# Half-slot gathers in token pairs, the first twelve issued inside the key stage

## The chip, the cores and the metric

The kernel runs on the 8 NeuronCores of one Trainium2 chip as one program. Its time is the device time of the slowest core, in microseconds (us). TensorE is the matmul engine (PE in the profile, PEld its weight loads), VectorE is DVE, ScalarE is ACT, GpSimd is POOL, SyncE is SP.

## What is computed

Two trunk layers of a diffusion backbone over 256 latent tokens and 128 context tokens (D = 1024), in fp32. Each layer has a mixer part and an expert part. The expert part retrieves, for every token, experts out of a table of 16384 for each layer, over 8 heads:

```python
def peer(h, wq, subkeys, u_tab, v_tab):
    ...
        q = (xt @ wq).reshape(t, PEER_HEADS, 2, PEER_DKEY // 2)
        s1 = jnp.einsum('thd,nd->thn', q[:, :, 0], subkeys[0]).astype(jnp.float32)
        s2 = jnp.einsum('thd,nd->thn', q[:, :, 1], subkeys[1]).astype(jnp.float32)
        v1, i1 = lax.top_k(s1, PEER_TOPK)
        v2, i2 = lax.top_k(s2, PEER_TOPK)
        ...
        sc, pos = lax.top_k(cand, PEER_TOPK)
        ids = jnp.take_along_axis(cidx, pos, axis=-1)
        g = jax.nn.softmax(sc, axis=-1).astype(xt.dtype)
        ue = u_tab[ids]
        ve = v_tab[ids]
        a = jax.nn.gelu(jnp.einsum('thkd,td->thk', ue, xt))
        return jnp.einsum('thk,thkd->td', g * a, ve)
```

With 8 heads and the best 16 of each, a token has 128 slots, each of which names one row of u and one row of v, of 1024 floats.

## The kernel before

Cores 0 to 4 work for the latents, cores 5 to 7 for the context. In layer 1 each core needs the result for its own tokens alone, at most 52 (`T_OWN`), and there the expert part goes by gathering the rows of u and v that the slots name. It has three stages, each a block of its own: all engines meet at its end, so a stage starts when the last engine has finished the one before.

**Norm** (`norm`, line 388) leaves the tokens turned, as a high and a low part (`b.hhi`, `b.hlo`), and loads the first four of eight weight units of 1 MB.

**The key stage** (`own_key_scores`, line 1908). Four rounds c, each with two weight units and 16 candidates for four score sets, which are two heads. ScalarE makes the high part of a unit (`high_unit`), VectorE the low part (`low_unit`, line 254), but for the last three units, whose low part GpSimd makes. TensorE multiplies (`query`), turns the queries (`turn`) and scores (`score`). VectorE then takes the best 16 of each set (`best`, lines 1997 to 2009) and the best 16 of the 50 sums that two sets can give (`Choice.sums`, lines 1620 to 1636). When four heads have their sums, `Choice.decide` (lines 1697 to 1722) turns positions into key numbers, `second_keys` (line 1670) multiplies by the second key's numbers, on GpSimd for heads 0 to 3 and on VectorE for heads 4 to 7, and `finish` (lines 1678 to 1683) makes the gates and writes `out`. In the order on VectorE, heads 0 to 3 are decided after round 2 and finished after round 3. After the last `finish`, TensorE turns `out` (`Choice.turn`, line 1648) and ScalarE keeps it (`Choice.keep`, lines 1662 and 1663), with a slot in each partition and a token in each column.

**The gather** (`gather_experts`, line 2426). VectorE makes the expert numbers (lines 2483, 2486), then copies the identity's columns into `row_picks` (line 2487) and clears the weight window (2489). TensorE turns the high and the low part of the tokens back into rows (line 2524), ScalarE keeps them (2476). Then one round for each of the 52 tokens t:

- GpSimd issues an indirect DMA for 128 rows of u (line 2463) and one for 128 rows of v (line 2468), in a ring of 4. The u of token t waits until the product of t - 4 is done, the v until the sum of t - 4 is done. Both stand in one queue.
- TensorE spreads the token's row over all partitions (lines 2535, 2537), two tokens ahead.
- VectorE multiplies it with the u rows and adds up (line 2505). ScalarE takes the gelu (2479). VectorE multiplies by the gate into a column of the window (2497), after the product of the next token.
- TensorE multiplies v by the window, whose other columns are zero, into row t of the sum (line 2549). A round has four matmul records there, and two of each spreading line.

```python
if t >= RING:
    pool.wait_ge(dotted, t - RING + 1)
...
if t >= RING:
    pool.wait_ge(summed, t - RING + 1)
```

Then the gated sum is added to the tokens (lines 2512, 2515) and `final` writes them out.

Of the kernel before, what the change touches and what calls it, by code (L numbers as in the profile page):

```python
# [27 lines left out]
P = 128  # L28
# [38 lines left out]
RAW = 4  # L67
# [1515 lines left out]
class Choice:  # L1583
# [5 lines left out]
    def __init__(self, nc, ctx, b, l, heads):  # L1589
# [14 lines left out]
        self.ge = sb("row_reached", [P, SLOTS, TOPK])  # L1604
        self.eq = sb("column_equal", [P, 2, SLOTS, TOPK])
        self.out = sb("slots", [P, NQ, 3, SLOTS])
        self.e = sb("exps", [P, HH, TOPK])
# [300 lines left out]
def own_key_scores(nc, b, a, l, landed):  # L1908
# [7 lines left out]
    with ExitStack() as ctx:  # L1916
# [11 lines left out]
        choice = Choice(nc, ctx, b, l, DECIDED)  # L1928
        with stage(nc, "keys_in", "k_turned", "k_copied", "high", "split", "split_pool", "multiplied", "q_kept", "q_turned",
                   "qt_kept", "scored", "picked", "dve_done", *Choice.SEMAPHORES, also=landed) as (  # L1930
                keys_in, k_turned, k_copied, high, split, split_pool, multiplied, q_kept, q_turned, qt_kept, scored, picked,
                dve_done, *choice_sems), nc.Block() as block:
            choice.semaphores(*choice_sems)

# [15 lines left out]
            def _(act):  # L1950
# [25 lines left out]
                for n in range(choice.decisions):  # L1976
                    choice.exponentials(act, n)
                choice.keep(act, b)

            @block.gpsimd  # L1980
            def _(pool):
# [3 lines left out]
                for n in range(choice.decisions - 1):  # L1985
                    choice.second_keys(pool, n)

            @block.vector
            def _(dve):
# [21 lines left out]

                for n in range(NORM_AHEAD, 4):
                    low_unit(dve, b, high, multiplied, split, n, ahead=NORM_AHEAD)
                for c in range(N):
# [5 lines left out]
                    if c >= per_decision and c % per_decision == 0:  # L2020
                        choice.decide(dve, b, link, c // per_decision - 1)
                for n in range(choice.decisions - 1):
                    choice.finish(dve, link, n)
                choice.decide(dve, b, link, choice.decisions - 1)
                choice.second_keys(dve, choice.decisions - 1)
                choice.finish(dve, link, choice.decisions - 1)

            @block.tensor
            def _(pe):
# [41 lines left out]
                choice.turn(pe, b)  # L2071
# [354 lines left out]
def gather_experts(nc, b, a, l):  # L2426


    RING = 4
    W = 64  # L2430
    assert T_OWN <= W
    with ExitStack() as ctx:
        sb = lambda n, s, dt=F32: ctx.enter_context(sbuf(nc, n, s, dt))
        ps = lambda n, s: ctx.enter_context(psum(nc, n, s, F32))
        idf = sb("expert_ids_f", [P, T_OWN])
        ids = sb("expert_ids", [P, T_OWN], U32)
        u = sb("u_rows", [P, RING, D])
# [12 lines left out]
        with stage(nc, *names, "numbered", "ids_ready", "cleared", "picks_ready", "turned", "rows_kept", "spread",  # L2450
# [31 lines left out]
            def _(dve):  # L2482
# [17 lines left out]
                for t in range(T_OWN):  # L2500
                    dve.wait_ge(spread, t + 1)
                    dve.wait_ge(u_in[t % RING], 16 * (t // RING + 1))
                    if t:
                        dve.wait_ge(dotted, t)
# [219 lines left out]
```

## Time and profile before

| | us |
|---|---|
| median of 3 runs (2046.59 to 2054.67) | 2047.38 |
| the profiled execution, its own time | 2042.59 |
| its span on the slowest core, core 7 | 2040.8 |
| spans of the 8 cores | 2022.5 to 2040.8 |
| PE busy (share of the span) | 1685.1 (83%) |
| DVE busy | 1380.7 (68%) |
| ACT busy | 837.9 (41%) |
| POOL busy | 283.9 (14%) |

Shares are averages over stages that have different limits, so the stage in question is read by stretches and by its order of time. Times in a trace count from the start of the core's span. The line number of an operation is that of the code above. The gather has 104 indirect transfers, 54.53 MB in the queue of GpSimd.

### The profile page before, as it was taken

Reading aid. Unit: us, or ns where it says so; the run is one execution under the profiler, and the core shown is the slowest. Engines: PE = TensorE matmul, PEld = TensorE weight load, DVE = VectorE, ACT = ScalarE, POOL = GpSimd, SP = SyncE. Lnnn points to the kernel's source line nnn. Section 1 sums busy time; section 2 is a strip of 40 time slices with the busy share of each in tenths; the row PEclk is TensorE's granted clock in tenths of the full one; section 3 lists DMA queues with packets and bytes.
Section 4 is the critical chain, followed back from the end, with each engine's and each line's share of the span. In section 5 each row is a group of like instructions: output and inputs, shape, how many; then the busy total and the mean of one; then the engine's idle time right before and its main releaser. Section 6 shows DMA issues by size and latency. Waiting matters only on the chain. (4 is left out here: it accounts for less than half of the span.)

```text
span 2040.8 us, 24812 instructions; the slowest of 8 cores (2022.5 to 2040.8 us)
## 1 busy us (share of the span) xinstructions
PE 1685.1 (83%) x8860; PEld 1365.5 (67%) x8860; DVE 1380.7 (68%) x2343; ACT 837.9 (41%) x1250; POOL 283.9 (14%) x250
## 2 busy tenths in 40 slices
PE   2688877977885759999999999999989668637996
PEld 2466665766845649999999999999867556423332
DVE  5478654883898757777777777777656557594343
ACT  1222453423317964444455544455354356411000
POOL 0360020001500000000000000000023110135553
PEclk7799877997897879999999999999989969777998
DMA  9897324975620599999898888899176149407996
GB/s 260 199 290 232 92 94 136 311 254 93 148 93 1 149 203 255 248 242 242 207 211 217 210 211 210 210 211 215 54 227 206 48 155 310 167 0 223 319 338 205
DMA packets 264411, 392.74 MB, mean 192 GB/s; under 512 B 23937, under 2 KB 173729, under 8 KB 264161
## 3 DMA queue, kind: packets, MB, share of 16 engines
q1 hardware_dynamic: 215249, 319.27, 58.7%
q0 software_dynamic: 16400, 56.16, 8.7%
q10 hardware_dynamic: 32640, 15.74, 3.4%
q8 instruction: 71, 1.16, 0.3%
q14 instruction: 51, 0.42, 0.1%
HBM read 371.43 MB, written 21.71 MB: 193 GB/s over the span
## 5 line engine op out<-in xcount | busy, mean ns | idle before, releaser
L230 PE MATMUL ps_act<-h_hi,u_hi 128*128 128x256 f32 x1024 | 290.9, 284 | 18.3 <-DVE u_lo L2355 18.3
L244 ACT ACTIVATE w_high<-w_raw 128x2048 fp32r<-128x2048 f32 x93 | 177.7, 1914 | 284.6 <-PE proj_acc L232 154.8
L231 PE MATMUL ps_act<-h_lo,u_hi 128*128 128x256 f32 x1024 | 291.0, 284 | 0.0
L232 PE MATMUL ps_act<-h_hi,u_lo 128*128 128x256 f32 x1024 | 291.0, 284 | 0.0
L254 DVE TENSOR_TENSOR w_low<-w_raw,w_high 128x2048 fp32r<-128x2048 f32 x86 | 203.9, 2377 | 69.0 <-PE proj_acc L232 34.6
L230 PEld LDWEIGHTS ps_act<-h_hi,u_hi 128*128 128x128 f32 x1024 | 197.5, 193 | 23.6 <-DVE u_lo L2355 18.7
L2374 DVE TENSOR_TENSOR v_lo<-gates_tile,v_hi 128x1024 fp32r<-128x1024 f32 x128 | 156.9, 1225 | 80.6 <-ACT v_hi L2335 80.5
L254 POOL TENSOR_TENSOR w_low<-w_raw,w_high 128x2048 fp32r<-128x2048 f32 x7 | 33.7, 4815 | 1261.8 <-ACT w_high L244 1261.8
L230 PE MATMUL expert_acc<-v_hi,w_hi 128*128 128x512 f32 x512 | 200.9, 392 | 0.2 <-DVE v_lo L2374 0.2
L231 PEld LDWEIGHTS ps_act<-h_lo,u_hi 128*128 128x128 f32 x1024 | 197.6, 193 | 4.9
L231 PE MATMUL expert_acc<-v_lo,w_hi 128*128 128x512 f32 x512 | 200.7, 392 | 0.0
L232 PE MATMUL expert_acc<-v_hi,w_lo 128*128 128x512 f32 x512 | 199.2, 389 | 0.0
L232 PEld LDWEIGHTS ps_act<-h_hi,u_lo 128*128 128x128 f32 x1024 | 197.4, 193 | 0.0
L2350 DVE STREAM_TRANSPOSE gates_tile<-gates_tile 128x1024 f32<-128x1024 f32 x128 | 158.4, 1239 | 11.9 <-PEq L2120 9.1
L230 PE MATMUL proj_acc<-w_high,h_hi 128*128 128x512 f32 x296 | 123.5, 417 | 52.0 <-DVE w_low L254 35.0
L2355 DVE TENSOR_TENSOR u_lo<-gates_tile,u_hi 128x1024 fp32r<-128x1024 f32 x128 | 156.7, 1225 | 1.3 <-ACT u_hi L2312 1.0
L2312 ACT ACTIVATE u_hi<-gates_tile 128x1024 fp32r<-128x1024 f32 x128 | 134.8, 1053 | 5.1 <-DVE gates_tile L2350 5.0
L2335 ACT ACTIVATE v_hi<-gates_tile 128x1024 fp32r<-128x1024 f32 x128 | 135.4, 1058 | 2.5 <-issue 0.6
L2505 DVE CUSTOM_DVE_ANT_0 products<-u_rows,ps_token 128x1024 f32<-128x1024 f32 x52 | 63.5, 1222 | 107.5 <-DMA u_rows<-peer_u_in,expert_ids 104.7
L2327 ACT ACTIVATE w_hi<-gates_tile 128x256 fp32r<-128x256 f32 x128 | 53.4, 417 | 189.8 <-PE expert_acc L232 186.3
L232 PE MATMUL proj_acc<-w_high,h_lo 128*128 128x512 f32 x296 | 120.7, 408 | 0.0
L231 PE MATMUL proj_acc<-w_low,h_hi 128*128 128x512 f32 x296 | 120.4, 407 | 0.0
(367 smaller groups left out, 3396.2 us busy)
## 6 DMA issues: line engine op xcount, KB each, us to landing
w_raw<-w_in_in SPq DMA_DIRECT2D x64, 1024.0 KB, 9.3
gates_tile<-peer_u_in SPq DMA_DIRECT2D x512, 128.0 KB, 6.2
gates_tile<-peer_v_in SPq DMA_DIRECT2D x128, 512.0 KB, 6.9
late_rows<-w_mod_in SPq DMA_DIRECT2D x32, 512.0 KB
next_rows<-w_mod_in SPq DMA_DIRECT2D x32, 512.0 KB
gates_tile<-gate_scratch ACTq DMA_DIRECT2D x120, 128.0 KB, 6.7
w_raw<-w_branch_in SPq DMA_DIRECT2D x12, 1024.0 KB, 7.9
proj<-w_mod_in SPq DMA_DIRECT2D x16, 512.0 KB, 7.8
```

Of the source, the lines that this page charges most:

```text
L230: pe.matmul(out, ah, bh, start=first, stop=False, skip_group_check=True)
L231: pe.matmul(out, ah, bl, start=False, stop=False, skip_group_check=True)
L232: return pe.matmul(out, al, bh, start=False, stop=last, skip_group_check=True)
L244: act.activation(b.whi[:, n % b.spl, :], b.wraw[:, raw, :], ACT.Copy).then_inc(high, 1)
L254: dve.tensor_tensor(b.wlo[:, n % b.low_spl, :], b.wraw[:, (n + first) % RAW, :], b.whi[:, n % b.spl, :].bitcast(F32), ALU.subtract).then_i ...
L2312: act.activation(uhi[:, e % 2, :], u_t[:, e % 2, :], ACT.Copy).then_inc(u_high, 1)
L2327: act.activation(whi[:, e % 2, :], wt[:, e % 2, :], ACT.Copy).then_inc(w_high, 1)
L2335: act.activation(vhi[:, e % 2, :], v[:, e % ROW_RING, :], ACT.Copy).then_inc(v_high, 1)
L2350: dve.transpose(u_t[:, e % 2, :].rearrange("p (k m c) -> p m k c", m=4, c=32), u[:, e % ROW_RING, :].rearrange("p (m k c) -> p m k c", m=4 ...
L2355: dve.tensor_tensor(ulo[:, e % 2, :], u_t[:, e % 2, :], uhi[:, e % 2, :].bitcast(F32), ALU.subtract)\
L2374: dve.tensor_tensor(vlo[:, e % 2, :], v[:, e % ROW_RING, :], vhi[:, e % 2, :].bitcast(F32), ALU.subtract).then_inc(v_low, 1)
L2505: dve.tensor_tensor_reduce(prod[:, :], u[:, t % RING, :], xb[:, t % 2].rearrange("p c n -> p (c n)"), 1.0, 0.0, ALU.mult, ALU.add, accum_o ...
```

## The change

In layer 1 the 128 slots of a token are parted in two halves, heads 0 to 3 and heads 4 to 7. One indirect DMA fetches the 64 rows of a half for two tokens, so 26 pairs times 2 halves give 52 rounds. All rounds of the first half come ahead of those of the second. Partitions 0 to 63 hold the even token of a pair, 64 to 127 the odd one.

Heads 0 to 3 are decided after round 1 and finished and numbered after round 2 of the key stage. ScalarE writes each slot twice, TensorE turns, ScalarE takes the even tokens for the lower and the odd ones for the upper partitions. As soon as the first half's indices are there, GpSimd issues the u and v transfers of the first six rounds, inside the key stage. The rings have 6 places each: weight units that have been used (`wraw`), and the x tiles and gates that layer 1 no longer needs. The turning of the token rows, the picks and the clearing of the window move into the key stage.

```diff
+PAIRS = T_OWN // 2
+HALVES = 2
+HALF = SLOTS // HALVES
+GATHERS = HALVES * PAIRS
+GATHER_RING = 6
+WINDOW = 64
+@contextmanager
+def gather_buffers(nc, b):
+    free = [b.wraw[:, i // 2, i % 2 * D:i % 2 * D + D] for i in range(2 * RAW)]
+    free += [b.x[:, 0, :], b.x[:, 1, :], b.gate[0][:, 0, :], b.gate[0][:, 1, :]]
+    b.u_ring, b.v_ring = free[:GATHER_RING], free[GATHER_RING:]
...
+def gather_rows(pool, b, a, l, q, dotted, summed, u_in, v_in):
+    slot = q % GATHER_RING
+    index = bass.IndirectOffsetOnAxis(ap=b.ids[:, q // PAIRS, q % PAIRS:q % PAIRS + 1], axis=0)
+    if q >= GATHER_RING:
+        pool.wait_ge(dotted, q - GATHER_RING + 1)
+    pool.indirect_dma_start(out=b.u_ring[slot], out_offset=None, in_=a["peer_u"].rearrange("l n d -> (l n) d"),
+                            in_offset=index).then_inc(u_in[slot], 16)
+    if q >= GATHER_RING:
+        pool.wait_ge(summed, q - GATHER_RING + 1)
+    pool.indirect_dma_start(out=b.v_ring[slot], out_offset=None, in_=a["peer_v"].rearrange("l n d -> (l n) d"),
+                            in_offset=index).then_inc(v_in[slot], 16)
```

In the key stage, on ScalarE, GpSimd, VectorE and TensorE in turn:

```diff
+                    if c == per_decision:
+                        choice.exponentials(act, 0)
+                def keep_half(i):
+                    act.wait_ge(numbered, i + 1)
+                    for k, src in enumerate((choice.out[:, 0, 0, half(i)], choice.ids[:, half(i)])):
+                        last = act.activation(twice[:, i, k, :, :], src.unsqueeze(1).to_broadcast([P, 2, HALF]), ACT.Copy)
+                    last.then_inc(doubled, 1)
+                    act.wait_ge(half_turned, i + 1)
+                    for parity in range(2):
+                        rows = slice(64 * parity, 64 * parity + 64)
+                        src = pt[rows, i, 0:2 * P].rearrange("p (k t n) -> p k t n", k=2, n=2)[:, :, 0:PAIRS, parity]
+                        act.activation(b.pair_gates[rows, i, :], src[:, 0, :], ACT.Copy)
+                        last = act.activation(b.ids[rows, i, :], src[:, 1, :], ACT.Copy)
+                    last.then_inc(ids_in, 1)
+                keep_half(0)
+                for i, r in enumerate((b.rows_hi, b.rows_lo)):
+                    act.wait_ge(rows_turned, i + 1)
+                    act.activation(r[:, :], acc[:, :, :].rearrange("p c n -> p (c n)"), ACT.Copy).then_inc(rows_kept, 1)
+                for n in range(1, choice.decisions):
                     choice.exponentials(act, n)
-                choice.keep(act, b)
+                keep_half(1)
...
+                pool.wait_ge(split, 2 * N - len(by_pool) - NORM_AHEAD)
+                pool.wait_ge(split_pool, len(by_pool))
+                pool.wait_ge(ids_in, 1)
+                for q in range(GATHER_RING):
+                    gather_rows(pool, b, a, l, q, None, None, u_in, v_in)
...
+                def number(i):
+                    dve.wait_ge(choice.ready, i + 1)
+                    link(dve.scalar_tensor_tensor(choice.off[:, 0:HALF], choice.out[:, 0, 1, half(i)], float(NK),
+                                                  choice.out[:, 0, 2, half(i)], ALU.mult, ALU.add))
+                    dve.tensor_scalar(choice.ids[:, half(i)], choice.off[:, 0:HALF], float(l * N_EXPERTS), None, ALU.add)\
+                        .then_inc(numbered, 1)
...
                 for n in range(NORM_AHEAD, 4):
                     low_unit(dve, b, high, multiplied, split, n, ahead=NORM_AHEAD)
+                dve.tensor_copy(b.pick[:, :, :, :].rearrange("p t h n -> p (t h) n"),
+                                b.ident[:, 0:T_OWN].unsqueeze(2).to_broadcast([P, T_OWN, HALF])).then_inc(prepared, 1)
...
-                    if c >= per_decision and c % per_decision == 0:
-                        choice.decide(dve, b, link, c // per_decision - 1)
-                for n in range(choice.decisions - 1):
-                    choice.finish(dve, link, n)
-                choice.decide(dve, b, link, choice.decisions - 1)
-                choice.second_keys(dve, choice.decisions - 1)
-                choice.finish(dve, link, choice.decisions - 1)
+                    if c == per_decision - 1:
+                        choice.decide(dve, b, link, 0)
+                    if c == per_decision:
+                        choice.finish(dve, link, 0)
+                        number(0)
+                choice.decide(dve, b, link, 1)
+                choice.second_keys(dve, 1)
+                choice.finish(dve, link, 1)
+                number(1)
...
-                choice.turn(pe, b)
+                turn_half(0)
+                pe.wait_ge(q_kept, N)
+                for i, h in enumerate((b.hhi, b.hlo)):
+                    if i:
+                        pe.wait_ge(rows_kept, i)
+                    for k in range(KD):
+                        last = pe.transpose(acc[:, k // 4, (k % 4) * P:(k % 4) * P + P], h[:, k, 0:P].bitcast(F32),
+                                            b.ident)
+                    last.then_inc(rows_turned, 1)
+                turn_half(1)
```

The rounds of the gather keep their form, with q for t, a ring of 6 and the window's two columns W - 1 and W. The column that is not the slot's own token's is multiplied by zero (`parity`):

```diff
-                for t in range(T_OWN):
+                for q in range(GATHER_RING, GATHERS):
+                    gather_rows(pool, b, a, l, q, dotted, summed, u_in, v_in)
...
-                    dve.tensor_tensor(wd[:, t % RING, W - 1:W], act_out[:, t:t + 1], b.slots[:, 0, t:t + 1],
-                                      ALU.mult).then_inc(weighed, 1)
+                    dve.tensor_scalar(b.window[:, q % GATHER_RING, W - 1:W + 1], b.parity[:, :], act_out[:, q:q + 1],
+                                      gates[:, q:q + 1], ALU.mult, ALU.mult).then_inc(weighed, 1)
...
-                        last = pe.matmul(acc[0:W, c, :], wd[:, t % RING, W - 1 - t:2 * W - 1 - t],
-                                         v[:, t % RING, c * 512:c * 512 + 512], start=(t == 0), stop=(t == T_OWN - 1),
-                                         skip_group_check=True)
+                        last = pe.matmul(acc[0:W, c, :], b.window[:, slot, W - 1 - t:2 * W - 1 - t],
+                                         b.v_ring[slot][:, c * 512:c * 512 + 512], start=(q == 0),
+                                         stop=(q == GATHERS - 1), skip_group_check=True)
```

## Rows read from the trace of the kernel before

**Rows 1.** List of the cores: span of each, mean granted TensorE clock.

```profile
core 2: 2040.0 us, clock 0.916
...
core 7: 2040.8 us, clock 0.907
```

**Rows 2.** Stretches of core 7: length, PE, PEld, DVE, ACT, POOL, PEclk, DMA share, GB/s.

```profile
1815.00:1830.00 15.00, 0.00 (x0) 0.00 (x0) 14.35 (x71) 0.26 (x1) 2.34 (x1) 0.50 0.00 1
1830.00:1845.00 15.00, 0.97 (x4) 0.60 (x5) 12.32 (x32) 1.02 (x3) 0.00 (x0) 0.50 0.00 0
1860.00:2000.00 140.00, 129.94 (x343) 48.97 (x342) 55.97 (x129) 8.73 (x43) 79.54 (x85) 0.99 0.97 322
2000.00:2020.00 20.00, 16.32 (x40) 5.78 (x38) 6.51 (x15) 1.02 (x5) 8.99 (x10) 0.91 0.88 271
```

**Rows 3.** Timeline of VectorE in the key stage: start us, us, line, operation.

```profile
1779.85 0.89 DVE L1997 MAX8 best_keys<-ps_s 128x8 f32<-128x128 f32 x4 [1.70 <-PE ps_s L2056]
...
1791.24 5.07 DVE L1620 TENSOR_TENSOR sums<-best_keys 128x32 f32<-128x32 f32 x8
...
1803.90 0.73 DVE L1620 TENSOR_TENSOR sums<-best_keys 128x32 f32<-128x32 f32 x8
...
1815.26 0.23 DVE L1697 TENSOR_TENSOR exps<-best_sums 128x64 f32<-128x64 f32 x1
...
1822.44 0.89 DVE L1997 MAX8 best_keys<-ps_s 128x8 f32<-128x128 f32 x4
...
1830.75 0.22 DVE L1678 TENSOR_REDUCE gate_stats<-exps 128x4 f32<-128x64 f32 x1
...
1832.61 0.22 DVE L1697 TENSOR_TENSOR exps<-best_sums 128x64 f32<-128x64 f32 x1
```

**Rows 4.** Timeline of all engines, end of the key stage and start of the gather.

```profile
1842.92 0.90 PE L1648 MATMUL ps_slots<-cst,slots 128*128 128x128 f32 x3 [31.11 <-DVE slots L1683]
1843.86 0.49 ACT L1662 ACTIVATE slots_t<-ps_slots 128x384 f32<-128x384 f32 x1 [10.74 <-PE ps_slots L1648]
...
1844.93 1.94 PE L2524 MATMUL ps_rows<-cst,h_hi 128*128 128x128 f32 x8 [1.11 <-PEq L1932]
...
1845.29 3.62 DVE L2487 CAST row_picks<-cst 128x6656 fp32r<-128x6656 f32 x1
1845.66 4.17 POOL L2463 DMA_INDIRECT u_rows<-peer_u_in,expert_ids  x1 [20.94 <-DVE expert_ids L2486]
...
1850.10 0.94 POOL L2468 DMA_INDIRECT v_rows<-peer_v_in,expert_ids  x1 [0.27 <-issue]
...
1851.07 0.79 PE L2535 MATMUL ps_token<-h_rows_hi,row_picks 128*128 128x512 f32 x1 [1.11 <-ACT h_rows_lo L2476]
...
1851.66 0.63 PE L2537 MATMUL ps_token<-h_rows_lo,row_picks 128*128 128x512 f32 x1
...
1858.28 3.19 PE L2549 MATMUL expert_acc<-v_rows,weight_window 128*64 128x512 f32 x4 [1.33 <-DVE weight_window L2497]
```

**Rows 5.** Tile of the u rows (first row), then timeline of TensorE's last sums.

```profile
L2505 DVE CUSTOM_DVE_ANT_0 products<-u_rows,ps_token x52: 1220/1222/1223, 1854.5 to 2023.3; 128x1024 f32<-128x1024 f32 x52
...
2009.15 3.54 PE L2549 MATMUL expert_acc<-v_rows,weight_window 128*64 128x512 f32 x4 [2.76 <-DVE weight_window L2497]
...
2020.20 1.93 PE L2549 MATMUL expert_acc<-v_rows,weight_window 128*64 128x512 f32 x4
...
2023.19 5.36 PE L2549 MATMUL expert_acc<-v_rows,weight_window 128*64 128x512 f32 x12
```

**Rows 6.** Timeline of the gather: a descriptor writing and a weighing beside it.

```profile
2016.44 0.94 POOL L2468 DMA_INDIRECT v_rows<-peer_v_in,expert_ids  x1 [1.34 <-PE expert_acc L2549]
...
2016.54 0.15 DVE L2497 TENSOR_TENSOR weight_window<-gelu_out,slots_t 128x1 f32<-128x1 f32 x1
```

**Rows 7.** Tile of the v rows: time from issue to landing.

```profile
DMA to landing us min/median/max: 5.0/7.6/12.0
```

More of the change, by code:

```diff
@@ L2423, in _, with gather_experts @@
                     add(s)
[L2426 to L2431, printed above, removed]
+def gather_experts(nc, b, a, l, u_in, v_in):
+    W = WINDOW
+    assert T_OWN <= W and T_OWN % 2 == 0
     with ExitStack() as ctx:
@@ L2445, in gather_experts @@
+        act_out = sb("gelu_out", [P, GATHERS])
         gx = sb("gated_sum", [P, D])
-        pr = ps("ps_rows", [P, 2, 512])
         xb = ps("ps_token", [P, 2, 2, 512])
         acc = ps("expert_acc", [P, 2, 512])
-        names = [f"{x}_in{i}" for x in "uv" for i in range(RING)]
-        with stage(nc, *names, "numbered", "ids_ready", "cleared", "picks_ready", "turned", "rows_kept", "spread",
-                   "dotted", "gelu_done", "weighed", "summed", "gated", "added") as (
-                *in_sems, numbered, ids_ready, cleared, picks_ready, turned, rows_kept, spread, dotted, gelu_done,
-                weighed, summed, gated, added), nc.Block() as block:
-            u_in, v_in = in_sems[:RING], in_sems[RING:]
+        gates = b.pair_gates[:, :, :].rearrange("p h j -> p (h j)")
@@ L2518, in _, with spread_pair @@
             def _(pe):
-                for i, h in enumerate((b.hhi, b.hlo)):
-                    if i:
-                        pe.wait_ge(rows_kept, i)
-                    for k in range(KD):
-                        last = pe.transpose(pr[:, k // 4, (k % 4) * P:(k % 4) * P + P], h[:, k, 0:P].bitcast(F32), b.ident)
-                    last.then_inc(turned, 1)
-                pe.wait_ge(rows_kept, 2)
-                pe.wait_ge(picks_ready, 1)
-                def spread_token(t):
-                    if t >= 2:
-                        pe.wait_ge(dotted, t - 1)
+                def spread_pair(q):
+                    if q >= 2:
+                        pe.wait_ge(dotted, q - 1)
+                    pick = b.pick[:, q % PAIRS, :, :].rearrange("p h n -> p (h n)")
@@ L2538, in spread_token @@
                                          skip_group_check=True)
                     last.then_inc(spread, 1)
-                spread_token(0)
-                spread_token(1)
-                for t in range(T_OWN):
-                    if t + 2 < T_OWN:
-                        spread_token(t + 2)
-                    pe.wait_ge(weighed, t + 1)
-                    pe.wait_ge(v_in[t % RING], 16 * (t // RING + 1))
+                spread_pair(0)
+                spread_pair(1)
+                for q in range(GATHERS):
+                    slot, t = q % GATHER_RING, 2 * (q % PAIRS)
+                    if q + 2 < GATHERS:
+                        spread_pair(q + 2)
+                    pe.wait_ge(weighed, q + 1)
+                    pe.wait_ge(v_in[slot], 16 * (q // GATHER_RING + 1))
```

135 lines of the change are left out of this document (69 added, 66 removed).

## Prediction

> **What bounds the kernel now.** I read the list of cores first [rows 1]: core 7 is the slowest and core 2 is 0.8 us behind it, so a gain counts only if every core gets it. All eight run the code that is changed. The table of stretches comes next [rows 2]. From 1815 to 1845 us the DMA engines carry nothing and VectorE is busy for 14.35 and 12.32 of 15 us: the end of the key stage is a chain on VectorE. From 1860 to 2000 us the picture is turned round: the DMA share is 0.97 at 322 GB/s, and VectorE is busy for 40% (55.97 of 140 us). TensorE is busy for 129.94 of 140 us, so it is close behind the DMA. The timelines fill this in.
>
> VectorE in the key stage [rows 3]: heads 0 to 3 are complete at 1815.26 us, when their decision begins; it takes 7.18 us. A round of 16 candidates and sums takes 8.31 us (1822.44 to 1830.75), finishing a half 1.86 us. The last result is there when TensorE turns it, at 1842.9 us [rows 4].
>
> The start of the gather [rows 4]: 2.0 us after that result the next stage starts (1844.93), the first descriptors are written from 1845.66, TensorE turns the token rows until 1851.07, the first product starts at 1854.5 [rows 5] and the first sum with v rows at 1858.28. The 52 tokens end with a group of three sums at 2023.19, which takes 5.36 us [rows 5]: 2028.55. What follows (12 us of closing work) isn't touched.
>
> From 1858.28 to 2028.55 are 170.3 us, 3.27 us a token. Two floors lie under this [rows 2, 5]. A transfer is 128 rows of 4 KB, 0.524 MB; at 322 GB/s that is 1.63 us a transfer, 3.26 us a token. Where all data are there, TensorE goes from 2020.20 to 2023.19: 2.99 us a token. So the gather is DMA-bound, by 0.27 us a token only.
>
> **The change, part by part.**
>
> *Bytes and instructions of the gather.* 26 pairs times 2 halves are 52 rounds of 128 rows for u and for v, as 52 tokens were: the same 104 transfers, products, spreads and sums, in the same shapes. The weighing has 2 columns in place of 1 and stays near its 0.15 us [rows 6]. Cost: zero, hidden by VectorE's 60% of idle time; uncovered it would be 52 times some 0.02 us.
>
> *Decision of heads 0 to 3 a round earlier.* Its 7.18 us only change places with a round of 8.31 us; the sum of the chain is the same. GpSimd's last weight split, which it could meet, ends before it. Zero.
>
> *Clearing and picks in the key stage.* The picks shrink from 128x6656 in 3.62 us [rows 4] to 128x3328, 1.81 us, against 1.70 us in which VectorE waits for the first scores [rows 3]: 0.1 to 0.2 us. The window (768 columns against 512 in 0.48 us) and the parity columns lie in the wait for the first weight unit. With that cover gone they would cost 1 us.
>
> *Numbering* adds two operations on 128x64 for each half. Such an operation takes 0.22 to 0.23 us [rows 3]: 0.45 us for a half, 0.9 us on VectorE's chain. The chain ends at 1842.9 + 1.1 = 1844.0.
>
> *From the last result to the indices* there were three turns in 0.90 us and two copies, the 128x384 one in 0.49 us [rows 4]. Now: two doublings on ScalarE (0.3 us each, as 128x128 is a third of that copy and something of it is fixed), two turns (0.6), four small copies (0.9). With hand-overs 2.4 us, to 1846.4; the stage's end brings the new block to 1846.7, which is 1.8 us later than now. Bounds: 1845.5 to 1848.
>
> *The 12 transfers.* The first half is numbered at 1815.3 - 8.3 + 7.2 + 8.3 + 1.9 + 0.4 + 0.2 = 1825.0; 2.4 us later the indices are there, and GpSimd, whose other work is done, writes descriptors at 1.21 us each (0.94 and a gap of 0.27 [rows 4]): 12 take 14.5 us, to 1841.9. The first took 4.17 us, beside the 3.62 us cast [rows 4]; if that is its own price the last ends at 1845.2, still ahead of the stage's end, which waits for GpSimd too. So neither value is on the path. Behind GpSimd in this block waits nothing else. SP has no work here but clearing semaphores, and its loads are done. The transfers take 12 times 1.63 = 19.5 us from 1828.4, to 1848: nearly all land before they are wanted.
>
> *Turning the token rows* (two sets of eight turns, 1.94 us a set on TensorE [rows 4], and two copies of 128x1024 on ScalarE, some 1 us each by the length) goes under VectorE's last round, where TensorE is idle [rows 2]. The second exponential stands behind the copies on ScalarE; they end near 1833.5, and it is asked for at 1833.3 and wanted at 1841. Zero.
>
> *The head of the gather.* The block begins with spreads at the low clock (0.79 us for the first of four matmuls, then 0.63 us each, of which a part overlaps [rows 4]): first spread at +2.0, product to +3.3, second product to +5.1, weighed, first sum at +5.3 us. That is 1852.0 in place of 1858.28: 6.3 us.
>
> *The body.* TensorE's floor: 1852.0 + 49 x 2.99 + 1.3 (its first sum takes 3.19 us [rows 4] at the low clock, not 1.93 [rows 5]) + 5.36 = 2005.2. The DMA's floor: the next v rows may be asked for when the first sum is done, 1855.2; from 1856.1, with the descriptors, 91 transfers of 1.628 us end at 2004.3; what a landing takes beyond its own transfer (5.0 - 1.6 us, by the shortest of them [rows 7]) and the last sum of 1.93 us give 2009.6. The DMA's is the later one. The two are within 5 us, so irregular arrivals cost something: 1 us is taken, which gives 2010.5, **18 us** less than 2028.55. The ring of 6 helps here, as a late transfer is covered by six rounds and no longer by four. A part of the present loss is of this sort: after an idle of 2.76 us TensorE fell to its lower level and its sum took 3.54 us in place of 1.93 [rows 5].
>
> One estimate stands beside this and carries nothing above. The Trainium skill (DMA: Bandwidth & Descriptors, Anatomy of one DMA — SWDGE (gpsimd) path) gives about 2 us and 436 GB/s for such a transfer, 1.2 us of moving; by that only TensorE's floor would be left, 23 us less. The trace disagrees: 322 GB/s at a share of 0.97.
>
> All this is against the profiled execution, 2042.59 us with a span of 2040.8 us; the median of the runs is 4.8 us above it. The difference is carried over: 2047.4 - 18 = **2029.4 us**.
>
> **The rivals.**
>
> *1. Descriptors hold VectorE up.* The eight additions beside GpSimd's weight splits took 5.07 us in place of 0.73 us [rows 3], so the two engines do lock each other out of something. If each of the 12 descriptor writings holds one VectorE operation for its 0.94 us, the chain and all behind it are 11.3 us later: gain 7 us, 2040.7. Against it: a weighing with two inputs ran in 0.15 us fully inside a descriptor writing of 0.94 us [rows 6]. The Trainium skill (SBUF — State Buffer, Who interferes with whom) says that a VectorE instruction with two SBUF inputs contends with a GpSimd instruction that reads SBUF. By that rule the decision of the second half would meet the writings if they count as reading; the trace shows no delay in the weighing. Chance 0.08.
>
> *2. Only the head moves.* The rounds keep 3.31 us (168.8 us between the first and last product, over 51) although 12 transfers are ahead: 1852.0 + 51 x 3.31 + 1.9 = 2022.7, 2041.5 us in all. For it: a refill can only be asked for as fast as TensorE frees buffers, and u and v share GpSimd's order, so that a late sum holds back a u. Against it: the eight transfers of the present ring keep the DMA at 0.97. Chance 0.10.
>
> *3. The early issue fails.* If the indices come only at the end of the key stage (ScalarE's queue, or GpSimd held out by VectorE), the 12 writings run from 1844.0 to 1858.5 and the stage ends there. First sum 1864.1, next v rows from 1868.2, 148.2 us of transfers, 3.4 and 1.9: 2021.7, or 2040.6 in all. Nothing in the order of the queues asks for it. Chance 0.04.
>
> *4. Slower: the transfers lose rate.* With 12 in flight, and rows of two tokens in one transfer, the row reads could lose bandwidth. From 2000 to 2020 us the rate was 271 GB/s at a share of 0.88 [rows 2]. Held throughout, 91 transfers take 1.93 us each, 176 us: the last sum ends at 2037.6, 9 us later than now, 2056.4. It decides from 286 GB/s down, where the 18.9 us of the sum are gone; over 0.5% slower needs less than 269. For it: TensorE and the DMA are so close that nothing absorbs it. Against: the bytes per row and the size of a transfer stay, and over 140 us the mean is 322 GB/s. Chance 0.06.
>
> **How the numbers follow.** The forecast has 0.72; the other cases have the rest. A measurement of this kernel can tell about 0.5%, 10 us, from no change. Its own range is 2021 (TensorE's floor, and a stage that ends a microsecond earlier, with the spread of a median) to 2036 (a ragged DMA). Rivals 1 to 3 lie at 2040.6 to 2041.5 and most of their weight is taken in with a high end of 2042. Faster by over 0.5% (below 2037): 0.72 and a half of rivals 1 and 2, less some for a forecast that misses its own range: 0.78. Within 0.5%: 0.17. Slower: 0.05.
>
> **What would show it.** Right: the descriptor writings of 12 transfers from about 1827 to 1842 us by the old clock, 0.94 us each; DMA share from there on; the second decision still some 7.2 us; the first sum 6 us earlier against the old trace; rounds of about 3.1 us; the last sum near 2010 us. Wrong: decision operations longer beside the writings (rival 1); a DMA share of 0.97 with rounds of 3.3 us or a rate under 300 GB/s (rivals 2, 4); writings after the last numbering (rival 3); the stage's end held by GpSimd.

## The result, and the profile after

The changed kernel takes 2044.16 us (median of 20 runs, 2033.7 to 2150.08), the kernel before 2053.25 us in the 20 runs beside them. The ratio of the two is 0.9954, with a 95% interval of 0.9937 to 0.9971. On 2047.4 us this is a gain of 5.9 to 12.9 us, where 18 were forecast. In some executions of either kernel the cores run at a lower clock and take longer: they are in the medians of 20 runs and are left out of every ratio. Of the 14.8 us between the forecast and 2044.16 us, 5.9 are in the kernel before itself. The changed kernel was timed once more beside the kernel before on another chip (the fifth experiment): 0.9922 (0.9892 to 0.9952), a gain of 9.8 to 22 us. The forecast's ratio is 2029.4 / 2047.4 = 0.9912: the first interval excludes it and the second does not; both hold a gain of 9.8 to 12.9 us.

The profiled execution took 2034.65 us. Its list of the cores answers to [rows 1]:

```profile
core 0: 2009.4 us, clock 0.901
core 1: 2033.0 us, clock 0.901
core 2: 2021.7 us, clock 0.896
...
core 7: 2011.5 us, clock 0.911
```

Core 1 is the slowest now. It came late into layer 1: the cores end their last norm at different times, up to 23 us apart in this trace, in code that is not changed. So the two traces are compared by stages, as a mean over the 8 cores. The points are the start of the first candidate, the start of the last finishing reduction, the start of the first product, the start of the last sum, and the end of the span:

| us, mean of 8 cores | key stage | to the first product | body | tail | all |
|---|---|---|---|---|---|
| before | 61.8 | 12.3 | 172.6 | 13.0 | 259.7 |
| changed | 63.0 | 9.5 | 161.7 | 12.7 | 246.9 |
| changed, another chip | 62.7 | 8.6 | 162.8 | 12.4 | 246.5 |
| the forecast, for core 7 | +0.65 | 6.4 | 161.2 | as before | 18.1 less |

The stages give 12.8 us in the mean of the cores, which lies at the upper end of the interval of the measured gain. The body is what was forecast. The way to the first product is not.

VectorE in the key stage of core 1, as [rows 3], with start, duration, line and operation:

```profile
1785.66 1.89 DVE L2099 CAST row_picks<-cst 128x3328 fp32r<-128x3328 f32 x1
1787.83 0.89 DVE L2069 MAX8 best_keys<-ps_s 128x8 f32<-128x128 f32 x4 [0.28 <-PE ps_s L2145]
...
1799.28 5.09 DVE L1621 TENSOR_TENSOR sums<-best_keys 128x32 f32<-128x32 f32 x8
...
1815.00 0.22 DVE L1698 TENSOR_TENSOR exps<-best_sums 128x64 f32<-128x64 f32 x1
...
1822.18 0.89 DVE L2069 MAX8 best_keys<-ps_s 128x8 f32<-128x128 f32 x4
...
1832.74 0.20 DVE L2089 TENSOR_SCALAR slot_ids<-best_column 128x64 f32<-128x64 f32 x1
...
1838.10 0.79 DVE L1621 TENSOR_TENSOR sums<-best_keys 128x32 f32<-128x32 f32 x8
```

The picks are cast in 1.89 us, heads 0 to 3 are decided from 1815.00, a round ahead, and the first half is numbered at 1832.74. The second group shows the transfers: GpSimd writes the twelve descriptors as soon as the indices are there (start, duration, idle time before and what ended it):

```profile
1835.70 1.05 POOL L1940 DMA_INDIRECT w_raw<-peer_u_in,expert_ids  x1 [11.24 <-ACT expert_ids L2036]
1837.02 0.94 POOL L1944 DMA_INDIRECT w_raw<-peer_v_in,expert_ids  x1 [0.27 <-issue]
...
1844.33 1.13 POOL L1944 DMA_INDIRECT x<-peer_v_in,expert_ids  x1 [0.27 <-issue]
```

The first takes 1.05 us, not 4.17 as in [rows 4], where a cast of 3.62 us ran beside it. In experiment 2 the first writing stands at the gather's start, as in the kernel before, with no cast beside it, and takes 1.05 us too: so the long one goes with the cast. All engines at the stage's end, core 1, as [rows 4]:

```profile
1849.42 1.09 POOL L1944 DMA_INDIRECT gates<-peer_v_in,expert_ids  x1 [0.27 <-issue]
...
1850.34 1.22 DVE L1684 TENSOR_REDUCE slots<-column_equal 128x64 f32<-128x1024 f32 x1
...
1853.74 0.17 ACT L2036 ACTIVATE expert_ids<-ps_qt 64x26 uint32<-64x26 f32 x1
1859.90 1.28 ACT L2562 ACT_TABLE_LOAD   x1 [5.99 <-PEq L1975]
...
1859.94 0.77 PE L2600 MATMUL ps_token<-h_rows_hi,row_picks 128*128 128x512 f32 x1 [6.61 <-PEq L1975]
...
1862.03 1.22 DVE L2580 CUSTOM_DVE_ANT_0 products<-w_raw,ps_token 128x1024 f32<-128x1024 f32 x1 [9.98 <-PE ps_token L2602]
...
1863.53 0.94 POOL L1940 DMA_INDIRECT w_raw<-peer_u_in,expert_ids  x1 [13.02 <-DVE dots L2580]
...
1865.22 1.93 PE L2615 MATMUL expert_acc<-w_raw,weight_window 128*64 128x512 f32 x4 [0.43 <-DVE weight_window L2571]
```

GpSimd's last descriptors are written at 1850.51 and the last indices are there at 1853.91. Nothing is left to do, and yet ScalarE and TensorE start the next block at 1859.90 and 1859.94, six microseconds later, released by nothing but the block's own beginning (PEq). The table of stretches (length, PE, PEld, DVE, ACT, POOL, PEclk, DMA share, GB/s) tells what ends in between:

```profile
1837.00:1850.00 13.00, 1.97 (x8) 1.57 (x8) 12.38 (x52) 1.32 (x3) 10.28 (x11) 0.50 0.94 313
1850.00:1859.00 9.00, 0.69 (x2) 0.29 (x2) 1.91 (x5) 1.04 (x6) 0.51 (x1) 0.50 0.75 248
1859.00:1863.00 4.00, 3.06 (x7) 2.48 (x8) 0.97 (x1) 1.28 (x1) 0.00 (x0) 0.50 0.00 0
1870.00:2000.00 130.00, 125.99 (x338) 47.98 (x338) 60.45 (x126) 8.52 (x42) 78.60 (x84) 1.00 0.98 336
```

The transfers issued early carry 313 GB/s until 1850 and still run until about 1859: then the share falls to 0.00, and the block begins. From the last indices to the first spread it takes 2.8 to 6.0 us on the eight cores of this trace, and on each of them the last packet of the early transfers ends 1.1 to 1.3 us before that spread. In the gather, the fourth row, the share is 0.98 at 336 GB/s and TensorE is busy for 125.99 of 130 us. The row of the u products and TensorE's last sums answer to [rows 5]:

```profile
L2580 DVE CUSTOM_DVE_ANT_0 products<-w_raw,ps_token x52: 1220/1222/1223, 1862.0 to 2016.0; 128x1024 f32<-128x1024 f32 x52
```

```profile
2012.86 1.93 PE L2615 MATMUL expert_acc<-w_raw,weight_window 128*64 128x512 f32 x4
...
2015.85 1.93 PE L2615 MATMUL expert_acc<-w_raw,weight_window 128*64 128x512 f32 x4
...
2017.62 3.60 PE L2615 MATMUL expert_acc<-x,weight_window 128*64 128x512 f32 x8
```

52 products in 154.0 us, 3.02 us a round against 3.31 before. The last sums follow each other in 2.99 us as they did.

### The profile page after: what moved, and what is told of

Same layout as the page of the kernel before. It is cut to its first block and busy times, and to the rows that moved or that the text cites. A ratio compares the mean times of both kernels' runs of the same rounds, so it can differ in the third digit from the quotient of the medians.

```text
span 2033.0 us, 24833 instructions; the slowest of 8 cores (2009.4 to 2033.0 us)
## 1 busy us (share of the span) xinstructions
PE 1698.0 (84%) x8861; PEld 1382.2 (68%) x8861; DVE 1389.1 (68%) x2348; ACT 838.9 (41%) x1260; POOL 276.1 (14%) x250
## 5 line engine op out<-in xcount | busy, mean ns | idle before, releaser
L230 PEld LDWEIGHTS ps_act<-h_hi,u_hi 128*128 128x128 f32 x1024 | 198.2, 194 | 23.0 <-DVE u_lo L2464 18.1
L230 PE MATMUL proj_acc<-w_high,h_hi 128*128 128x512 f32 x296 | 128.1, 433 | 47.3 <-DVE w_low L254 30.4
L231 PE MATMUL proj_acc<-w_low,h_hi 128*128 128x512 f32 x296 | 126.1, 426 | 0.0
L2580 DVE CUSTOM_DVE_ANT_0 products<-w_raw,ps_token 128x1024 f32<-128x1024 f32 x52 | 63.5, 1222 | 90.8 <-PE ps_token L2602 75.6
L232 PE MATMUL proj_acc<-w_high,h_lo 128*128 128x512 f32 x296 | 125.5, 424 | 0.0
```

What stands on the lines that cost most here:

```text
L230: pe.matmul(out, ah, bh, start=first, stop=False, skip_group_check=True)
L231: pe.matmul(out, ah, bl, start=False, stop=False, skip_group_check=True)
L232: return pe.matmul(out, al, bh, start=False, stop=last, skip_group_check=True)
L2580: dve.tensor_tensor_reduce(prod[:, :], b.u_ring[slot], xb[:, q % 2].rearrange("p c n -> p (c n)"), 1.0, 0.0, ALU.mult, ALU.add, accum_out= ...
```

## The experiments

The four stage means of each run stand in the order of the table above: key stage, to the first product, body, tail. Theory A at the start (theory 1 in what was expected): the end of the key stage's block waits until the transfers that GpSimd issued inside it have landed, and this costs 2.8 to 6.0 us on the cores of the trace; the body's gain is the head start's and the larger ring's together. Rival B: the ring of 6 alone makes the body shorter. Rival C: the transfers issued early hold up the engines of the key stage. Rival D, after the first results: the body is now bound by TensorE and no longer by the DMA. Edits are against the changed kernel where nothing else is said. Experiments 1 to 4 shared a chip, 5 to 8 another, 9 to 11 a third.

**1. The key stage's block ends without GpSimd's drain.** All barriers stay, and the gather waits for each landing as before.

```diff
-                *choice_sems), nc.Block() as block:
+                *choice_sems), nc.Block(no_gpsimd_drain=True) as block:
```

> The changed kernel, but the key stage ends with a plain barrier: GpSimd no longer drains its own outstanding transfers there. In the changed kernel the first spread of the gather starts 2.9 to 6.0 us (mean 3.9) after the last indices are there, and 0.6 to 1.5 us after the twelfth transfer has landed. Theory 1 (the stage's end waits until GpSimd's twelve transfers have landed): the wait falls to 0.3 us, from the last result to the first product it takes 5.8 us in place of 9.5 (mean of the cores), the first product to the last sum stays at 162 us, and the kernel is 3.5 to 4 us faster than the changed one. Rival (the end waits for something else, such as code or another engine's queue): still 9.5 us and no change. Second rival (the wait goes, but the gather is bound by its transfers anyway): 5.8 us, but the first product to the last sum grows to 165 us, and the kernel gains nothing.

Measured: 2031.42 us, ratio 0.9933 (0.9911 to 0.9955). Stage means 62.7, 6.0, 161.8, 12.5: the way to the first product is 3.5 us shorter than in the changed kernel and the same on all eight cores. Core 7, all engines:

```profile
1841.13 1.10 POOL L1944 DMA_INDIRECT gates<-peer_v_in,expert_ids  x1 [0.27 <-issue]
...
1842.05 1.22 DVE L1684 TENSOR_REDUCE slots<-column_equal 128x64 f32<-128x1024 f32 x1
...
1845.44 0.17 ACT L2036 ACTIVATE expert_ids<-ps_qt 64x26 uint32<-64x26 f32 x1
1845.94 1.28 ACT L2562 ACT_TABLE_LOAD   x1 [0.33 <-PEq L1975]
...
1848.07 1.22 DVE L2580 CUSTOM_DVE_ANT_0 products<-w_raw,ps_token 128x1024 f32<-128x1024 f32 x1 [4.31 <-PE ps_token L2602]
```

The last indices are there at 1845.61 and the next block's first instruction starts 0.33 us later. The stretches around it and in the gather:

```profile
1842.00:1847.00 5.00, 1.70 (x5) 1.15 (x6) 1.66 (x4) 2.09 (x7) 0.23 (x1) 0.50 0.88 354
1847.00:1850.00 3.00, 3.00 (x9) 2.20 (x8) 1.45 (x3) 0.43 (x2) 0.43 (x1) 0.50 0.00 0
1850.00:1855.00 5.00, 4.84 (x14) 2.04 (x13) 3.24 (x7) 0.41 (x2) 1.77 (x3) 0.94 0.35 105
1860.00:1990.00 130.00, 122.79 (x328) 46.45 (x327) 58.98 (x123) 8.32 (x41) 76.40 (x83) 1.00 0.99 328
```

The transfers still run at the stage's end and end by 1847, behind the new block's start: the wait is gone, not the transfers. Theory A holds. After that the DMA engines stand idle, with a share of 0.35 from 1850 to 1855, as the next requests wait for buffers.

**2. No early issue.** Everything else of the change stays.

```diff
-                for q in range(GATHER_RING):
-                    gather_rows(pool, b, a, l, q, None, None, u_in, v_in)
...
-                for q in range(GATHER_RING, GATHERS):
+                for q in range(GATHERS):
```

> The changed kernel without the early issue: all 104 transfers are issued in the gather stage, the rest as changed (half-slots, ring of 6, rows turned early). If the head start of twelve transfers carries the gain of the body: no traffic at the end of the key stage, 9 us from the last result to the first product (the first transfer takes at least 5 us to land), and 171 us from the first product to the last sum, against 161.7 with the early issue and 172.6 before; the kernel is then 10 us slower than the changed one and near the one before. Rival (the ring of 6 carries it): 164 to 166 us. If the early writings also slow VectorE in the key stage, its 63.0 us from the first candidates to the last result fall to 62.3.

Measured: 2048.22 us, ratio 1.0015 (0.9995 to 1.0036). Stage means 62.4, 9.5, 171.4, 12.6. Core 0 in stretches, the end of the key stage and the first transfers:

```profile
1820.00:1842.00 22.00, 4.65 (x20) 3.86 (x20) 20.10 (x85) 3.85 (x11) 0.00 (x0) 0.50 0.00 1
1842.00:1848.00 6.00, 4.13 (x10) 2.48 (x8) 0.00 (x0) 1.81 (x5) 3.16 (x4) 0.50 0.33 74
```

The DMA engines are idle until the gather begins, and the body is within 1.2 us of before. The early issue carries 9.7 of the 10.9 us that the body gained. In the sum of the stages 3.8 of the 12.8 us stay without it, 2.7 of them ahead of the first product; the time of the slowest core shows none of this (1.0015, and 0.9995 at the least, where 3.8 us would be 0.998). The key stage is 0.3 to 0.6 us shorter than with the early issue: this is what the writings and the transfers cost VectorE in the mean, and the run can't part the two.

This run keeps the ordinary end of the block, with GpSimd's drain and no transfer inside the block. Core 0, whose last indices are there at 1842.95:

```profile
1843.22 1.28 ACT L2560 ACT_TABLE_LOAD   x1 [0.27 <-PEq L1975]
```

The next block starts 0.27 us later. So it is not the drain as such that takes time, but the transfers it waits for.

**3. A ring of 4, eight transfers early.**

```diff
-GATHER_RING = 6
+GATHER_RING = 4
```

> The changed kernel with a ring of 4, so 8 transfers are issued early in place of 12. They land some 14 us after the first writing, ahead of the last indices (18 us after it). Theory 1: no wait at the stage's end, 5.8 us from the last result to the first product. Head start theory: four transfers of 1.63 us less are ahead, so the first product to the last sum takes 161.7 + 6.5 = 168 us; sum: 3 us slower than the changed kernel. If the size of the ring matters beyond the head start: 170 us or more. If neither matters: 162 us and 4 us faster.

Measured: 2035.82 us, ratio 0.9951 (0.992 to 0.9981). Stage means 62.7, 6.0, 168.3, 12.7. With the ordinary end of the block the way to the first product is 6.0 us, as in experiment 1: eight transfers have landed when the indices of the second half come, so there is nothing to wait for. This is theory A a second time, by another road. The body loses 6.6 us of its gain, with four transfers less ahead (6.5 us at 1.63 us each).

**4. The kernel before with a ring of 6.**

```diff
-    RING = 4
+    RING = 6
```

> The kernel before with a ring of 6 in place of 4, nothing else. If late transfers cost time only because the ring is short: 172.6 us from the first product to the last sum fall to 167. If the gather is bound by the sum of its transfers (322 GB/s): 170 to 172 us, and the kernel is within 2 us of the one before.

Measured: 2046.52 us, ratio 1.0011 (0.9985 to 1.0036). Stage means 61.8, 12.3, 172.3, 13.1, those of before. Rival B falls: a larger ring brings nothing by itself here, it is the room for the head start.

**5 and 6. The changed kernel again, and experiment 1 again, on one chip.** No edit.

> The changed kernel once more, beside the kernel before on one chip, to read the mean over the cores of both. From the first candidates to the end of the span a core took 12.7 us less than before in the first traces (2.8 of the gap before the first product, 10.9 of the body, less 1.2 in the key stage), while the time of the slowest core moved by 9.4 us. If the two are the same thing and the rest is scatter, the mean over the cores' spans falls by 12 to 13 us and the ratio is 0.992 to 0.996. If the slowest core gains less than the others (arrivals spread further apart), the mean falls by 12 to 13 us and the slowest core by 9 or less.

> The changed kernel with a plain barrier at the key stage's end, once more, on the chip and in the rounds of the changed kernel. Theory 1: the gap before the first product is 6.0 us on every core against 8.5 to 11.7 us, so it is 3.5 to 4 us faster than the changed kernel, 15 to 17 us faster than before.

Measured: 2032.17 us, 0.9922 (0.9892 to 0.9952), and 2032.98 us, 0.9931 (0.9905 to 0.9956). The stage before the first product is 8.6 and 6.0 us, so the wait is there again and gone again. The whole times do not show it: 3.5 to 4 us had been expected, the median is 0.8 us higher, and two intervals 10 and 12 us wide can't tell the 2.6 us of the stages. What the plain end is worth is known from the traces alone. As to what was expected of the changed kernel's cores: their mean span is 2017.8 us here and 2031.1 us in experiment 8, the kernel before on the same chip. That is 13.3 us less, and the medians of the slowest core are 14.6 us apart, so nothing here shows that the slowest core gains less than the others.

**7. No low part in the spreading.** Experiment 1 without half of the spreading matmuls; the products then use the high part of the token rows alone, so this kernel leaves out the low part.

```diff
-                        pe.matmul(xb[:, q % 2, c, :], pick, b.rows_hi[:, cs], start=True, stop=False,
-                                  skip_group_check=True)
-                        last = pe.matmul(xb[:, q % 2, c, :], pick, b.rows_lo[:, cs], start=False, stop=True,
+                        last = pe.matmul(xb[:, q % 2, c, :], pick, b.rows_hi[:, cs], start=True, stop=True,
```

> The version with a plain barrier, without the low part of the token rows in the spreading: two matmuls of four are left out of each round, and with them the low part's share of the products. TensorE's round falls from 2.99 us by some 0.45 us to 2.5. If TensorE binds the body now (floor 158 us of 161.8): the transfers take over, whose floor from the first product is some 158 us as well (92 transfers of 1.63 us and the landing), so the body falls by no more than 2 to 4 us. If the transfers bind it already: no change at all, 161 to 162 us. If TensorE alone binds it: down to 140 us.

Measured: 2029.58 us, ratio 0.9914 (0.9887 to 0.9941). Stage means 62.6, 5.2, 160.9, 12.7. Core 5 in the gather:

```profile
1860.00:1990.00 130.00, 106.66 (x244) 31.28 (x242) 57.80 (x121) 8.24 (x41) 75.16 (x81) 0.97 0.97 317
```

TensorE's work falls to 106.66 of 130 us and the body is 0.9 to 1.4 us shorter, no more; the DMA share stays at 0.97. So the body is bound by the transfers and by the waits of their requests. Rival D falls.

**8. The kernel before, one execution**, for a second set of stage means.

> The kernel before, for a second trace on this chip. It should show 61.8 us from the first candidates to the last result, 12.3 us to the first product and 172 to 173 us of body as means over the cores, as its first trace. If the body is 2 us or more away from that, differences between versions of that size are scatter.

Measured: 2043.9 us, stage means 61.8, 12.0, 172.3, 12.8. Two traces of before agree within 0.3 us in each stage.

**9. Two more rounds in flight.** Experiment 1 with rings of 8. Two u and two v tiles are allocated inside the gather, and the rounds 6 and 7 are issued at its start without a wait.

```diff
-GATHER_RING = 6
+GATHER_RING = 8
+EARLY = 6
...
-    b.u_ring, b.v_ring = free[:GATHER_RING], free[GATHER_RING:]
+    b.u_ring, b.v_ring = free[:EARLY], free[EARLY:]
...
-                for q in range(GATHER_RING):
+                for q in range(EARLY):
...
+        more = sb("more_rows", [P, 4, D])
+        b.u_ring += [more[:, 0, :], more[:, 1, :]]
+        b.v_ring += [more[:, 2, :], more[:, 3, :]]
...
-                for q in range(GATHER_RING, GATHERS):
+                for q in range(EARLY, GATHERS):
```

> The version with a plain barrier and a ring of 8: the early issue stays at 6 rounds, and rounds 6 and 7 have buffers of their own that come free with the key stage, so their four transfers are issued as the gather starts and wait for no product or sum. In the version with a ring of 6 the DMA engines stand idle from some 5 us after the last result to 12 us after it, but for one u transfer. If that idle time is what the body pays for (the transfers bind it): it falls from 162 us by 4 to 5 us to 157 to 158, next to TensorE's floor of 155.4 us, and the kernel is 19 to 21 us faster than before. If the body is bound by TensorE and ragged arrivals: 161 to 162 us, no change against the ring of 6.

Measured: 2028.12 us, ratio 0.9903 (0.9875 to 0.9931), the lowest median of a kernel that leaves nothing out, though its interval overlaps that of experiment 1. Stage means 63.2, 6.0, 159.9, 12.8. Core 4, whose gather starts at 1851.9:

```profile
1855.00:1860.00 5.00, 5.00 (x14) 2.32 (x12) 3.11 (x8) 0.61 (x3) 3.39 (x4) 0.80 0.96 305
1870.00:2000.00 130.00, 124.94 (x335) 47.46 (x333) 60.16 (x126) 8.52 (x42) 74.78 (x80) 1.00 1.00 332
```

The four transfers fill the idle stretch after the twelve: some 3 to 8 us into the gather the share is 0.96, where it was 0.35 in experiment 1 (1850 to 1855, core 7). Of the 4 to 5 us hoped for, 2 come out of the body.

**10. The same with the ordinary end of the block, one execution.**

> The same ring of 8 with the changed kernel's own stage end, which drains. Theory 1: the gap before the first product is back at 8.5 to 9.5 us, and as the four transfers start only after it, the body is that of the ring of 8 with the plain end, 157 to 158 us: the two parts add up.

Measured: 2046.53 us, in an execution in which core 7 came late. Stage means 62.7, 9.7, 159.4, 12.9: the wait of the stage's end and the shorter body stand side by side, so the two parts add up in the stages. The body stays 1.4 us above the 157 to 158 expected.

**11. Experiment 9 without the low part in the spreading** (left out as in experiment 7).

> The plain end and the ring of 8, without the low part of the token rows in the spreading (that part is left out of the products). TensorE's floor is then below 140 us. If the transfers still bind with the ring of 8: the body stays at 156 to 158 us, as without this cut. If TensorE had become the bound there: 3 us or more below it. The sum of the transfers from the first writing, 104 of 1.6 us, sets the lower end near 153 us.

Measured: 2026.5 us, ratio 0.9893 (0.9857 to 0.9929). Stage means 63.8, 5.2, 159.2, 12.8. Again less work on TensorE takes only 0.7 us from the body: it is the transfers. The body is above the 156 to 158 us expected. The key stage is the longest of all, and one core makes it so. VectorE on core 7 at the start of the second decision:

```profile
1834.39 0.23 DVE L1698 TENSOR_TENSOR exps<-best_sums 128x64 f32<-128x64 f32 x1 [3.54 <-remote]
...
1836.94 0.17 DVE L1702 COPY index_steps<-key_index_f 128x4 f32<-128x4 f32 x1 [2.08 <-remote]
...
1839.21 1.23 DVE L1705 TENSOR_TENSOR row_reached<-best_pos_f,cst 128x1024 f32<-128x1024 f32 x1 [1.98 <-remote]
```

Three operations wait 3.54, 2.08 and 1.98 us, and the view names no instruction that ended the waits ("remote" is all that it can't name). The code and the kept trace tell more. Each of the three waits for nothing but VectorE's own count `dve_done`, which the operation before it raises when its result is there (`link`). In the trace that count rises at 1834.37, 1836.92 and 1839.18 us, while the operations that raise it ended at 1830.85, 1834.86 and 1837.23. In the traces without early transfers the next operation follows such an end 0.03 us later at the same places. In the first of the waits the DMA share is 0.99, and all packets are those of GpSimd's transfers. So VectorE is not held up at GpSimd's writings; the signal of its own result comes late.

Such a stall came on single cores in several traces with early transfers (two in the result's, one each in experiments 3, 6, 9 and 11: key stages of 63.5 to 71.4 us in place of 62.6) and in none of the 32 core traces of before and of experiments 2, 4 and 8, where no transfer runs then. That the transfers bring it about is likely by this count; how they do was not tried and stays open.

## Why the prediction was wrong

The sign was right, and so was the mechanism of the gain (a head start for a gather that the DMA bounds). The size was not: 18 us forecast, 12.4 to 12.8 by the stages, 5.9 to 12.9 by the runs. Two terms failed, the stage's end and the gain of the body. Point by point:

- **The 12 transfers, the step that failed.** It said that their last descriptors are ahead "of the stage's end, which waits for GpSimd too. So neither value is on the path", and of the transfers that "nearly all land before they are wanted". The descriptors were indeed done in time. But the step took GpSimd's part in the block's end to be its descriptors: the end waits for the landing of every transfer that GpSimd issued in the block, also of those that nobody wants yet. The forecast itself had the last landing at 1848 and the block's start at 1846.7. It named "the stage's end held by GpSimd" among the signs of being wrong, but gave it neither a price nor a chance. The loss against the forecast is 3.1 us in the mean of the result's trace (9.5 against 6.4), 2.2 us in the second, and the handover takes 6.0 us on the slowest core where experiment 1 has 0.33. Experiments 1, 2 and 3 take it away in three ways: no drain, no transfer in the block, transfers that have landed. The two slowest cores, 1 and 4, waited longest in the result's trace, 6.0 and 4.5 us.
- **The body, mis-sized from one core.** Its forecast end was right: 161.2 us against 161.7 and 162.8. The gain of 12.3 us was reckoned from core 7's 173.5 us, while the mean over the cores is 172.6 in the same trace; and core 7 itself, whose body is longer than the mean in each trace, now takes 164.9 and 165.9 us. So the gain is 10.9 and 9.5 us, 1.4 to 2.8 less. That the transfers are the bound is shown by experiments 7, 9 and 11; that TensorE is close behind shows in its busy time, 125.99 of 130 us on core 1.
- **The key stage.** 0.65 us were allowed in this stretch (the first numbering, and at most 0.2 us for the picks); it takes 1.2 and 0.9 us more. The writings beside it cost 0.3 us or so (experiment 2), the stalls on cores 2 and 3 the rest of the first value. The chain of copies and turns came as reckoned: 3.4 us from the start of the last reduction to that of the last indices in experiment 1 (1842.05 to 1845.44), and 6.0 us to the first product where 6.4 were forecast.
- **The sum.** The way to the first product gives 2.8 us in place of 6.5, which is 3.1 for the wait and 0.6 because core 7's was longer than the mean; with 1.4 in the body and 0.55 in the key stage, less 0.3 that the tail gives, this is the 5.3 us between 18.1 and 12.8. In the absolute time a second error stands beside it, the median of three runs: 2047.38 x 0.9954 = 2038 us would have been the changed kernel's time on the old scale, which is still above the forecast's own range (2036).
- **Rival 1** (each writing holds VectorE up, 11.3 us) is wrong in size by far: in the mean 0.3 us for twelve. One core alone lost 8.7 us (experiment 11, core 7: 71.4 for 62.7), by late signals and not writing by writing. The Trainium skill (SBUF — State Buffer, Who interferes with whom) has a VectorE instruction with two SBUF inputs contend with a GpSimd instruction that reads SBUF; that these writings are such a thing no run here shows: most cores show no delay beside them. The weighing was forecast near 0.15 us and takes 0.28, hidden as forecast. Core 1, timeline:

```profile
1864.88 0.28 DVE L2571 TENSOR_SCALAR weight_window<-token_parity,gelu_out,pair_gates 128x2 f32<-128x2 f32 x1
```

- **Rival 2** (only the head moves) is out: a round takes 3.02 us, not 3.31. **Rival 3** (indices too late) is out: the first writing starts at 1835.70, 2.8 us after the numbering ends. **Rival 4** (the rate falls) is out: 336 GB/s on core 1.

## What to carry to other kernels

A transfer that GpSimd issues inside a block belonged to that block until it had landed: count its landing, not its descriptors, against the block's end, or let the block end without GpSimd's drain where the consumers wait for the data themselves. A head start is not worth the time of all its transfers. The twelve are 19.5 us of transfers at 1.63 us each and brought 9.7 us of body, as the DMA engines stood idle behind them until buffers came free. The last four of them brought 6.6 us (experiment 3), and four more requests at once brought 2 (experiment 9). The ring was worth the head start that it made room for, nothing by itself. Reckon a gain from the mean over the cores and over more than one trace, as the core that was the slowest once can have a stage that is longer than the others'.

## What was not expected of the hardware

The wait at the stage's end is the first. The next block's first spread starts 1.1 to 1.3 us after the last early packet has ended, and the wait is 2.8 to 6.0 us long on the eight cores, against 0.33 us without the drain and 0.27 us with a drain that has no transfer to wait for.

The second is the late signal of VectorE's own result, up to 3.5 us where 0.03 us is usual (experiment 11). The third is the rate. Core 4 of experiment 9, stretches with the same columns:

```profile
1840.00:1845.00 5.00, 0.00 (x0) 0.00 (x0) 4.76 (x10) 0.00 (x0) 3.79 (x5) 0.50 1.03 407
1900.00:1960.00 60.00, 59.56 (x161) 22.73 (x160) 28.52 (x60) 4.06 (x20) 37.46 (x41) 1.00 1.00 327
```

The transfers issued early run at 407 GB/s, those of the gather at 327, at a full share in both. In experiment 1 every core has such a stretch of 5 us among the early transfers, at 407 to 415 GB/s, and stays between 317 and 336 in the gather. It goes with what the neighbour does, if the cores' clocks start together: in the first stretch above core 5 moves 200 GB/s, and in the pair 6 and 7 of the same trace 397 and 331 GB/s stand side by side, a sum of 728. In the gather the pairs of experiment 1 reach 653 to 661. The cores come up to 23 us apart, so a burst often falls where the neighbour is not gathering. No experiment held the neighbour still, so this reading is argued only. The Trainium skill (DMA: Bandwidth & Descriptors, Where 436 GB/s comes from) puts the fabric's limit for a core near 435 GB/s, and a core's half of the HBM stack that two cores share near 358. The traces agree so far: 407 to 415 GB/s stay under the first figure, and 317 to 336 with all cores gathering stay under the second. The sum of 728 lies slightly above twice the second, on the assumption that the clocks start together.
